# Weighted values of prompt attention: the value matrix made the stationary operand, two heads at a time in the two column halves of the TensorE array

## What was changed

The two operands of `weighted` are exchanged. Now 64 columns of v are stationary (128x64) and the turned probabilities move (128 columns), so the result has the channels of a head on 64 partitions and the queries along the row. Two neighbouring heads take the lower and the upper 64 partitions of `ps_o`, which are the two column halves of the array, and their products alternate chunk by chunk. Since a result that is laid out this way needs no turning, `turn_out` goes.

The factors 1/sum are needed along the row instead of on the partitions. For every item, `invert_sum` on DVE takes the reciprocal of a row sum and multiplies the identity by it (`inv_diag`); PE then multiplies a 128x64 block of ones by that diagonal, into the same half of `ps_r`. Once per block ACT copies `ps_r` to `inv_rows`, and DVE multiplies `ps_o` by it straight into `o_t`.

As heads go in pairs, `weighted` runs once for two items, two items later than before; `prob_t` gets four slots instead of two.

```diff
             def weighted(n):
                 qb, h = items[n]
                 if h == 0:
                     wait(pe, o_out, qb)
-                pe.wait_ge(t_out, last_group[n] + 1)
+                pe.wait_ge(t_out, last_group[n + 1] + 1)
+                c = slice((h // 2) * P, (h // 2 + 1) * P)
                 for k in range(qb + 1):
-                    mm = pe.matmul(ps_o[:, h * V_DIM:(h + 1) * V_DIM], prob_t[:, n % 2, k * P:(k + 1) * P],
-                                   v[:, k, h * V_DIM:(h + 1) * V_DIM], start=(k == 0), stop=(k == qb))
-                mm.then_inc(pv_done, 1)
+                    for i in range(2):
+                        r = slice(i * V_DIM, (i + 1) * V_DIM)
+                        pe.matmul(ps_o[r, c], v[:, k, (h + i) * V_DIM:(h + i + 1) * V_DIM],
+                                  prob_t[:, (n + i) % 4, k * P:(k + 1) * P], start=(k == 0), stop=(k == qb))
+                pe.wait_ge(diag_done, n + 2)
+                for i in range(2):
+                    mm = pe.matmul(ps_r[i * V_DIM:(i + 1) * V_DIM, c], env.ones[:, 0:V_DIM], inv_diag[:, (n + i) % 4, :],
+                                   start=True, stop=True)
+                mm.then_inc(pair_done, 1)
...
                 values(n)
-                if n > 0:
-                    weighted(n - 1)
-                    if items[n - 1][1] == 2 and items[n - 1][0] > 0:
-                        turn_out(items[n - 1][0] - 1)
-            weighted(len(items) - 1)
-            turn_out(NB - 1)
+                if n > 0 and n % 2 == 0:
+                    weighted(n - 2)
+            weighted(len(items) - 2)
...
+            def invert_sum(n):
+                k = n % 2
+                dve.wait_ge(exped, n + 1)
+                dve.reciprocal(rinv[:, k:k + 1], rsum[:, k:k + 1]).then_inc(inv_done, 1)
+                dve.wait_ge(inv_done, n + 1)
+                wait(dve, pair_done, n // 2 - 1)
+                dve.tensor_scalar(inv_diag[:, n % 4, :], env.ident[:, :], rinv[:, k:k + 1], None,
+                                  ALU.mult).then_inc(diag_done, 1)
             def normalise(qb):
-                dve.wait_ge(exped, (qb + 1) * H)
-                dve.reciprocal(rinv[:, qb, :], rsum[:, qb, :]).then_inc(inv_done, 1)
-                dve.wait_ge(inv_done, qb + 1)
-                dve.wait_ge(pv_done, (qb + 1) * H)
-                wait(dve, ot_done, qb - 1)
-                dve.tensor_tensor(o_tok[:, qb % 2, :].rearrange("p (h v) -> p h v", h=H),
-                                  ps_o[:, :].rearrange("p (h v) -> p h v", h=H),
-                                  rinv[:, qb, :].rearrange("p (h a) -> p h a", a=1).broadcast_to([P, H, V_DIM]),
-                                  ALU.mult).then_inc(o_out, 1)
+                dve.wait_ge(rows_out, qb + 1)
+                wait(dve, stored[qb % 2], 16 * (qb // 2))
+                dve.tensor_tensor(o_t[:, qb % 2, :, :], ps_o[:, :].rearrange("p (c t) -> p c t", c=4),
+                                  inv_rows[:, :].rearrange("p (c t) -> p c t", c=4), ALU.mult).then_inc(o_out, 1)
...
             def copy_out(qb):
-                act.wait_ge(ot_done, qb + 1)
-                wait(act, stored[qb % 2], 16 * (qb // 2))
-                act.activation(o_t[:, qb % 2, :, :], ps_ot[:, :].rearrange("p (c t) -> p c t", c=4),
-                               ACT.Copy).then_inc(ot_out, 1)
+                act.wait_ge(pair_done, (qb + 1) * (H // 2))
+                wait(act, o_out, qb)
+                act.activation(inv_rows[:, :], ps_r[:, :], ACT.Copy).then_inc(rows_out, 1)
...
-                    wait(act, pv_done, n - 1)
-                    act.activation(prob_t[:, n % 2, g * 512:g * 512 + w * P], ps_t[:, m % 2, 0:w * P],
+                    wait(act, pair_done, n // 2 - 1)
+                    act.activation(prob_t[:, n % 4, g * 512:g * 512 + w * P], ps_t[:, m % 2, 0:w * P],
                                    ACT.Copy).then_inc(t_out, 1)
-                if h == 4 and qb > 0:
+                if h == 0 and qb > 0:
                     copy_out(qb - 1)
```

More of the change, by code:

```diff
@@ L1210, in prompt_attention_phase @@
         prob = sb("prob", [P, 2, SEQ])
[L1211 to L1214, removed]
+        prob_t = sb("prob_t", [P, 4, SEQ])
+        rmax, nmax, rsum = sb("rmax", [P, 2]), sb("nmax", [P, 2]), sb("rsum", [P, 2])
+        rinv, inv_diag = sb("rinv", [P, 2]), sb("inv_diag", [P, 4, P])
+        inv_rows, o_t = sb("inv_rows", [P, 512]), sb("o_t", [P, 2, 4, P])
         ps_s = ctx.enter_context(nc.psum_tensor("pa_s", [P, 2, SEQ], F32))
@@ L1217, in prompt_attention_phase @@
         ps_o = ctx.enter_context(nc.psum_tensor("pa_o", [P, 512], F32))
-        ps_ot = ctx.enter_context(nc.psum_tensor("pa_ot", [P, 512], F32))
+        ps_r = ctx.enter_context(nc.psum_tensor("pa_r", [P, 512], F32))
         mask_in = sem("mask_in")
@@ L1221, in prompt_attention_phase @@
         exped, t_done, t_out = sem("exped"), sem("t_done"), sem("t_out")
-        pv_done, inv_done, o_out, ot_done, ot_out = (sem(n) for n in
-            ("pv_done", "inv_done", "o_out", "ot_done", "ot_out"))
+        inv_done, diag_done, pair_done, rows_out, o_out = (sem(n) for n in
+            ("inv_done", "diag_done", "pair_done", "rows_out", "o_out"))
         stored = [sem("stored0"), sem("stored1")]
@@ L1236, in _ @@
             for qb in range(NB):
-                sp.wait_ge(ot_out, qb + 1)
+                sp.wait_ge(o_out, qb + 1)
                 sp.dma_start(oa_dram[:, :, qb * P:(qb + 1) * P], o_t[:, qb % 2, :, :]).then_inc(stored[qb % 2], 16)
@@ L1327, in _ @@
                     softmax_max(n + 1)
+                invert_sum(n)
                 if h == 0 and qb > 0:
@@ L1339, in exponent @@
                     act.wait_ge(t_done, last_group[n - 2] + 1)
+                    act.wait_ge(inv_done, n - 1)
                 act.activation(prob[:, k, 0:(qb + 1) * P], ps_s[:, k, 0:(qb + 1) * P], ACT.Exp,
                                bias=nmax[:, k:k + 1], scale=SOFTMAX_SCALE,
-                               accum_out=rsum[:, qb, h:h + 1]).then_inc(exped, 1)
+                               accum_out=rsum[:, k:k + 1]).then_inc(exped, 1)
             def copy_out(qb):
-                act.wait_ge(ot_done, qb + 1)
-                wait(act, stored[qb % 2], 16 * (qb // 2))
-                act.activation(o_t[:, qb % 2, :, :], ps_ot[:, :].rearrange("p (c t) -> p c t", c=4),
-                               ACT.Copy).then_inc(ot_out, 1)
+                act.wait_ge(pair_done, (qb + 1) * (H // 2))
+                wait(act, o_out, qb)
+                act.activation(inv_rows[:, :], ps_r[:, :], ACT.Copy).then_inc(rows_out, 1)
             exponent(0)
```

## The computation

```python
for qb in range(8):                      # blocks of 128 queries
    for h in range(8):                   # heads
        s = q[qb, h] @ k[h].T * SOFTMAX_SCALE       # keys 0 .. (qb+1)*128
        s = where(k_pos <= q_pos, s, -inf)
        p = softmax(s)                               # exp(s - max) / sum
        o[qb, :, h*64:(h+1)*64] = p @ v[:, h*64:(h+1)*64]
```

## Baseline

| | us |
|---|---|
| median of three runs | 4257.51 (4257.23 to 4270.57) |
| the profiled execution | 4266.75 |
| its span, first to last instruction | 4264.9 |
| prompt attention, first score product to last copy | 1446.0 to 1630.8 of the span |
| mean granted TensorE clock over the span | 0.915 |

### Profiler output for the unedited kernel

One profiled execution on the slowest core, in us unless ns is written; L12 is line 12 of the kernel. 1 busy time (PEld: TensorE's weight loads), 2 busy tenths in 40 slices (PEclk: granted clock), 3 DMA queues, 4 the chain that ended last, 5 costly groups with the idle time before them and its releaser, 6 DMA issues. The chain is left out here.

```text
span 4264.9 us, 63017 instructions
## 1 busy us (share of the span) xinstructions
PE 3662.4 (86%) x24803; PEld 3313.4 (78%) x24803; DVE 1892.6 (44%) x2975; ACT 900.1 (21%) x1427; POOL 587.3 (14%) x543
## 2 busy tenths in 40 slices
PE   7999999789998897999577777766886999999967
PEld 7999999779994575666365666666885999999956
DVE  3434343442224443544365757574515343434453
ACT  3111111120001253444211111111423111111131
POOL 0000000200000004666122223131001000000112
PEclk9999999889998898999688878888997999999978
DMA  2111111122222004666201010100412111111122
GB/s 92 49 41 50 41 50 41 66 101 90 98 87 85 8 11 143 197 187 186 67 4 25 9 25 9 25 8 20 164 47 98 44 52 39 52 39 50 35 114 94
DMA packets 148432, 281.41 MB, mean 66 GB/s; under 512 B 58164, under 2 KB 97140, under 8 KB 147092
## 3 DMA queue, kind: packets, MB, share of 16 engines
q1 hardware_dynamic: 126324, 237.26, 16.8%
q0 software_dynamic: 12288, 37.77, 3.0%
q10 hardware_dynamic: 9536, 2.44, 0.3%
HBM read 233.48 MB, written 43.80 MB: 65 GB/s over the span
## 5 line engine op out<-in xcount | busy, mean ns | idle before, releaser
L79 PE MATMUL f_psg<-f_u_hi,f_w_hi 128*128 128x352 f32 x1056 | 346.2, 328 | 64.6 <-DVE f_w_lo L336 62.1
L428 DVE TENSOR_TENSOR c_x<-c_x,f_psd 128x352 f32<-128x352 f32 x480 | 246.5, 520 | 319.0 <-PE f_psd L81 319.0
L79 PE MATMUL f_psd<-f_hid_hi,f_w_hi 128*128 128x352 f32 x1056 | 351.0, 332 | 18.2 <-DVE c_x L428 9.8
L79 PE MATMUL f_psu<-f_u_hi,f_w_hi 128*128 128x352 f32 x1056 | 342.7, 325 | 5.5 <-DVE f_w_lo L336 5.5
L80 PE MATMUL f_psd<-f_hid_lo,f_w_hi 128*128 128x352 f32 x1056 | 342.3, 324 | 0.0
L80 PE MATMUL f_psg<-f_u_lo,f_w_hi 128*128 128x352 f32 x1056 | 342.0, 324 | 0.0
L81 PE MATMUL f_psg<-f_u_hi,f_w_lo 128*128 128x352 f32 x1056 | 341.9, 324 | 0.0
L81 PE MATMUL f_psd<-f_hid_hi,f_w_lo 128*128 128x352 f32 x1056 | 341.8, 324 | 0.0
L80 PE MATMUL f_psu<-f_u_lo,f_w_hi 128*128 128x352 f32 x1056 | 340.2, 322 | 0.0
L81 PE MATMUL f_psu<-f_u_hi,f_w_lo 128*128 128x352 f32 x1056 | 339.8, 322 | 0.0
L332 ACT ACTIVATE f_w_hi<-f_raw 128x1024 fp32r<-128x1024 f32 x132 | 136.6, 1054 | 915.4 <-PE f_psd L81 352.3
(11 more groups left out here) (397 smaller groups left out, 7889.2 us busy)
## 6 DMA issues: line engine op xcount, KB each, us to landing
f_raw<-in_ffn_gu SPq DMA_DIRECT2D x88, 512.0 KB, 4.2
sa_pages<-in_cache SPq DMA_DIRECT2D x256, 144.0 KB
f_raw<-in_ffn_d SPq DMA_DIRECT2D x44, 512.0 KB, 4.1
proj<-in_out SPq DMA_DIRECT2D x36, 528.0 KB, 2.9
inw_raw<-in_w_in_units SPq DMA_DIRECT2D x36, 512.0 KB, 4.1
h<-c_x SPq DMA_DIRECT2D x24, 528.0 KB, 2.7
r_old<-h SPq DMA_DIRECT2D x3, 4224.0 KB, 12.9
c_x<-proj SPq DMA_DIRECT2D x16, 528.0 KB
```

The source lines that it names most:

```text
L79: pe.matmul(out, w_hi, x_hi, start=start, stop=False)
L428: dve.tensor_tensor(a, a, ps_d[:, n % 2, 0:TB], ALU.add).then_inc(added, 1)
```

## Measured

The kernel needs nearly the same time, 0.17% more.

| | us |
|---|---|
| before, median of 17 runs | 4263.49 (4256.99 to 4272.44) |
| after, median of 17 runs | 4270.88 (4264.3 to 4280.13) |
| ratio after/before, with its 95% interval | 1.0017 (1.0010 to 1.0024) |
| the profiled execution of after, its span | 4269.1 |

The change makes the kernel slower by 7 us; 4263.49 times the ends of the interval is 4 to 10. A second set of runs gave 4272.62 (12 runs) against 4262.67 (35 runs), 1.0024 (1.0013 to 1.0034): 5.5 to 14.5 us.

A forecast was written before the change was run, and what follows sets the result against it. Two limits were seen: PE's work and the chain from scores to turning. The terms 3.1 + 2.3 + 8.1 + 1.8 − 0.1 − 0.4 − 1.2 + 2 = +15.6 us, on 4257.5, gave 4273, range 4257 to 4285.

The forecast's parts named there:

- small change: Rival, chance 0.36: switch of the array's form nearly hidden, clock rising at 1469 as now; +5 to +12 us, 4262 to 4270.
- the switch: PE entering and leaving the half-array form around weighted values: 0.29 us for each pair, bounds 0 and 0.45.
- The pace: PE's weighted values: half-array products 0.055 us apart, upper bound 0.109; W of 2.27 us per pair in block 7, against 3.46.
- the 7.57: Block 7 pair in us if the chain stayed covered (2V + 2S + W), from the rival that PE's work decides, chance 0.08.
- The chain: Scores to turning, uncovered in every second item: 3.11 us in block 4 to 3.82 in block 7; blocks 2 to 6 +8.1.
- Ends of blocks: DVE's multiplication at a block's end delays the next softmax_max by 0.8, 0.6, 0.3 and 0.1 us in blocks 2 to 5: +1.8.
- Block 7 and the tail: Block 7's pairs −0.1 us, its turn_out products gone −0.4, stage end after the last turning −1.2.
- Blocks 0 and 1: Pairs mostly at half clock get longer: +3.1 us in block 0, +2.3 in block 1.
- the 2 for the clock: Clock may rise as early as now or only in block 2: +2 us, bounds 0 and +8.
- DVE: Added reciprocals and diagonals, 0.45 us an item with 0.25 for a diagonal, hidden in DVE's gaps and costed at nothing.

The follow-up runs named there:

- kernel with the copies first: Changed kernel with ACT's copies of an item ahead of the next item's exponentials; 4265.54 us against 4262.67 for before, 1.0001; stage 189.5 us.
- kernel with the heads apart: Changed kernel with all weighted products of a pair's first head, then all of the second, instead of alternating; 4290.35 us against 4259.92 for before.
- kernel without the sums: Changed kernel without the division by row sums (no reciprocals, diagonals, products with ones or their copy); 4259.88 us in one run, stage 187.5 us.
- split_order: Changed kernel with both edits: weighted values split, half behind each item of a pair, and ACT's copies ahead of the next exponentials; 4256.50 us against 4262.67.
- after_again: The changed kernel, unaltered, profiled a second time; 4272.62 us against 4262.67 for before, stage 196.0 us.
- before_again: The kernel before, unaltered, profiled a second time; 4258.98 us in one run, stage 183.7 us.

## Afterwards

### Why the prediction was right, and where it wasn't

The kernel became slower, by the mechanism that was forecast, and 4270.9 was measured for 4273. But the size belongs to the smaller case: 7 us (4 to 10), where 13 to 24 were forecast. Neither reason of the rival "small change" held, though: the switch isn't hidden, and the clock didn't rise as early as before. That the number came so near is in part luck, for two things cancel in it. The median of the kernel before rose from the 4257.5 of three runs to the 4263.5 of 17, so the base was 6 us too low, and the step of 15.6 us was too large.

**The pace and the switch.** 32 instructions in 1.80 us are 0.056 each, where 0.055 were taken from the earlier trace rows. For the switch 0.29 us were taken. The turning ahead of a weighted product takes 0.99 (1612.61 to 1613.60) and 0.87 without one (1617.54 to 1618.41): 0.12 on entry. The four products with ones take 0.32 to the next scores, 0.10 above their own pace. The scores behind them take 1.82 (1615.72 to 1617.54), those before took 1.78. Together 0.26, and none of it is hidden, as it would be in the rival "small change": a second switch made the pair of the kernel with both edits 0.28 longer than the 7.57 that holds one. The Trainium skill says that a change of the tiling mode drains the engine ("TensorEngine Tiling (Array Packing)", Key Properties); the two gaps, 0.12 and 0.10 us, agree.

**The chain.** Forecast for block 7: 3.82; measured 3.82 (1617.54 to 1621.36). A pair: forecast 8.74, measured 8.75. In block 4 the pair's end reads so:

```profile
1519.01 1.35 PE L1250 MATMUL pa_s<-c_k_t,c_q_t 96*128 96x512 f32 x4
...
1519.15 0.61 ACT L1350 ACTIVATE pa_inv_rows<-pa_r 128x512 f32<-128x512 f32 x1
...
1519.79 0.69 DVE L1321 TENSOR_TENSOR pa_o_t<-pa_o,pa_inv_rows 128x512 f32<-128x512 f32 x1 [1.52 <-ACT pa_inv_rows L1350]
...
1520.20 0.71 PE L1263 MATMUL pa_t<-c_ident,pa_prob 128*128 128x128 f32 x5
...
1520.40 0.30 DVE L1301 TENSOR_TENSOR pa_s<-pa_s,pa_mask 128x128 f32<-128x128 f32 x1
...
1523.30 0.52 PE L1263 MATMUL pa_t<-c_ident,pa_prob 128*128 128x128 f32 x3 [1.31 <-ACT pa_prob_t L1360]
```

1520.20 to 1523.30 is 3.10, forecast 3.11. That the turning waits for the copies in blocks 4 to 7 is shown twice, by the bracket and by the kernel with the copies first.

**Ends of blocks: this term was mis-sized.** The prediction let the multiplication hold up the next softmax_max by 0.3 us in block 4. In the rows above the mask starts 0.20 behind the end of the scores, as it always does: no delay. The hand-overs were smaller than the 0.35 put in. The copy starts 0.14 us after the weighted values have made room for the next scores (1519.01), the multiplication right behind it, and the mask 1.39 behind those weighted values, where 1.65 were worked out. With that, the four delays shrink from 1.8 us to about 0.9. The second slip is larger: the first weighted values in a block belong to the block before it and are 0.22 us shorter. That was allowed for in block 1 and forgotten in blocks 2 to 6, five times 0.22, 1.1 us. Together the two take the forecast of +9.9 for blocks 2 to 6 to +7.9; the profiles show +9.2 and +8.3, with some half clock in block 2.

**Block 7 and the tail.** Forecast −1.7; measured −2.9 and −2.6. The 0.22 is a part of it. Most of the rest lies between the last two turnings, before and after:

```profile
1620.08 1.04 PE L1263 MATMUL pa_t<-c_ident,pa_prob 128*128 128x128 f32 x8
...
1623.90 1.06 PE L1263 MATMUL pa_t<-c_ident,pa_prob 128*128 128x128 f32 x8 [1.05 <-ACT pa_prob_t L1358]
```

```profile
1630.11 1.06 PE L1263 MATMUL pa_t<-c_ident,pa_prob 128*128 128x128 f32 x8 [1.06 <-ACT pa_prob_t L1360]
...
1633.22 1.09 PE L1263 MATMUL pa_t<-c_ident,pa_prob 128*128 128x128 f32 x8
```

At the end no scores are left to cover the chain. The kernel before waited 1.05 us there, 3.82 from one turning to the other; after the change the weighted values of a whole pair stand between the two, and it is 3.11. The prediction had every pair of the kernel before covered. From the last turning to the end of the stage it is 5.38 us (1633.22 to 1638.60), against 6.93 before (1623.90 to 1630.83): 1.55 less, where 1.2 was forecast.

**Blocks 0 and 1 and the clock.** Block 0: forecast +3.1, measured +2.7 and +2.5. A pair there takes 3.65 us where 3.80 were worked out: the prediction doubled the 0.29 of the switch to 0.58, and at half clock it came to some 0.4, of which 0.19 on entry (in block 1 a turning takes 0.62 ahead of weighted values, 1467.46 to 1468.08, and 0.43 without, 1465.61 to 1466.04). Block 1: +4.1, forecast +2.3 with part of the 2 for the clock. The return of the clock came 36.8 and 30.1 us into the stage, where the forecast, 1469 to 1490 in the span of before, is 23 to 44. The 6.7 us between the two are worth 2.0 in blocks 0 to 2. By the same rate, an estimate, the delay against before costs some 2 to 5 us, beside +2 with bounds of 0 and 8. The kernel with the heads apart agrees: its clock came back at 21.2, its order costs nothing in block 1 (last section), and that block took 15.7 us, 2.9 to 3.8 less than in the changed kernel.

**DVE.** A diagonal took 0.29 us where 0.25 were taken, near the upper bound; hidden, as forecast and as the kernel without the sums shows.

**The sum.** For the stage +15.6 were forecast, and the mean of two profiles of either kernel is 197.0 against 184.3, +12.7. Of the missing 2.9 the two slips are 2.0 and block 7 with the tail 1.0; blocks 0 and 1 gave 0.7 less, and the half clock in block 2 added about as much.

**What stays open.** The stage grew by 12.7 us, and the kernel by 7 in one set of runs and 10 in the other. The second interval holds the 12.7, the first doesn't. The other phases aren't equal from profile to profile, whatever the kernel: the attention of the samples, from the first to the last instruction on its tiles, took 432.9 to 441.5 us in the ten profiles. Whether the change gives something back there can't be told from these runs. Between kernels of the new form the stage and the whole go together (split_order against after_again: 16.0 and 16.1 us).

### What to carry to other kernels

Work on the bounding engine is also cover for a chain that runs elsewhere. Before such work is shortened or bunched, compare the chain with what is left to do on that engine between the two items it links, item by item and not in the mean. Here a product at half the price made the kernel slower while it stood behind every second item; the same product, split between the items and with the copies taken out of the chain, made it faster than before by 3 to 13 us. Part of that isn't the product's: the copies alone brought the stage of the old form to 181.4 us, against 180.0 with the operands exchanged, the split and the copies first. Try such an edit on the old form too before a gain is put down to the new one.

### What the runs showed of the hardware

**PE looks past a busy half of its array, but not far.** In the kernel with the heads apart, the program has the 16 instructions of the first head in block 7, then the 16 of the second, then the four with ones. In the rows shown, the first product with ones (lower half) starts at 1633.08, and weighted products of the second head (upper half), which stand ahead of it in the program, start at 1633.18 and 1633.30. So starts are not in program order across the halves. The recurrence of the kernel before has the same, between runs of six (a product of L2430 for one half starts at 2181.45, ahead of one of L2431 for the other, at 2181.55, that stands before it). The Trainium skill has matmuls start and end in program order ("TensorE: Matmul & The Clock Gate", The mechanism); for the starts the measurement says otherwise. The ends are modelled in this profile and tell nothing.

How far it looks is read from the length of the run. At full clock, from the weighted products to the next scores it takes 0.81 us in block 1, where each head has four instructions, and 0.81 where they alternate: nothing is lost. In block 2 it is 1.29, in block 3 1.73, in block 7 3.48, so a further chunk costs 0.44 to 0.48 us, its four instructions at the full 0.109 each; alternating, a chunk adds 0.22. An overlap of some four instructions at each seam is all there is: in the rows shown, the first product with ones starts right behind the 29th of 32 weighted products. So work for two halves has to alternate in the program, if not one by one then in short runs: in the recurrence, runs of six that follow each other without end still start 0.05 us apart.

**The clock came back later in six of seven profiles of the new form.** The half clock ended 30 to 37 us into the stage in six profiles of the new form and 21 to 23 in the three of the old. In the seventh of the new form, heads apart, it ended at 21.2, but it had also begun at 0.7 instead of 2.8, as in before_again. What PE did ahead of the rise differs: in block 0 it is busy for 66% after the change (9.55 of 14.42 us) and 74% before. Two turnings of block 0, a pair apart, after the change:

```profile
1446.26 0.47 PE L1263 MATMUL pa_t<-c_ident,pa_prob 128*128 128x128 f32 x1 [0.68 <-ACT pa_prob L1343]
...
1449.91 0.48 PE L1263 MATMUL pa_t<-c_ident,pa_prob 128*128 128x128 f32 x1 [0.76 <-ACT pa_prob L1343]
```

PE waits some 0.7 us there in each pair of 3.65, where one wait of 0.19 stood in a pair of 2.78. But these gaps alone don't settle it. Block 0 of the kernel with the heads apart has the same list, the same waits (0.68 and 0.76) and the same busy time of PE:

```profile
1448.29:1462.51 14.22, 9.54 (x47) 6.70 (x47) 8.09 (x38) 6.08 (x24) 0.00 (x0) 0.52 0.02 5
```

Its clock came back at 21.2 all the same, after 20.5 us at half clock as in the old form. So what holds the clock back in the others stays open.
